# Expert indices of groups 1 and 2 worked out between the head steps of the next group's attention

## The chip, the cores and the metric

The kernel runs on one core of one Trainium2 chip. The metric is the device time of one execution in microseconds. TensorE (PE) multiplies, VectorE (DVE) does the element work and the searches, ScalarE (ACT) the exponentials and copies, GpSimd (POOL) issues the gathers of table rows, SyncE (SP) issues all other transfers. Everything is float32.

## The reference, cut to what matters

One encoder layer over 1024 tokens of width 1024, in tiles of 128 tokens. Attention comes first (a dense branch A with 8 heads over all tokens, a windowed branch B with 8 heads), then gates, an output projection and a residual sum. After that comes a feed-forward part that picks experts by product keys:

```python
q = (xn @ wq).reshape(bsz, s, PEER_HEADS, 2, PEER_DQ // 2)
sc = jnp.einsum('bshcd,hcnd->bshcn', q, subkeys)
s1, i1 = lax.top_k(sc[..., 0, :], PEER_TOPK)      # 16 of 128, two halves, 8 heads
s2, i2 = lax.top_k(sc[..., 1, :], PEER_TOPK)
cand = (s1[..., :, None] + s2[..., None, :]).reshape(...)
top_s, ci = lax.top_k(cand, PEER_TOPK)            # 16 of 256
e_idx = take(i1, ci // PEER_TOPK) * PEER_NKEYS + take(i2, ci % PEER_TOPK)
gates = jax.nn.softmax(top_s, axis=-1)
a = einsum('cd,chkd->chk', xk, u_tab[e_idx])      # one row of u per token and expert
w = gates * gelu(a)
out = einsum('chk,chkd->cd', w, v_tab[e_idx])     # one row of v per token and expert
```

Each token uses 8 x 16 = 128 experts of 16384. Turning `ci` into `e_idx` and `gates` is the piece that the change moves.

## The kernel before, in words

The eight token tiles are worked through in four groups of 1, 2, 2 and 3 tiles (`SIZES`). Each group has a front: queries, attention, gating, output projection, norm, and the retrieval of its experts. The last three tiles then take a dense stage: 128 blocks of 128 experts each, where PE multiplies all tokens with all experts (L912), ACT applies gelu, DVE multiplies with a gate matrix (L1479) and PE multiplies with the rows of v (L920). The first five tiles (`SLOTTED`) take a sparse way instead: 640 slots. A slot is one expert rank of one tile: POOL gathers 128 rows of u and 128 rows of v (L1567, 0.5 MB each), DVE makes a dot product (L1486), and 20 slots later (`LAG`) adds the weighted v row (L1501). Rings of five buffers for u and for v bound how far the gathers run ahead.

Slots and fronts share the engines, and their order is fixed when the program is built. Each engine has generators for the front, for the dense stage and for the slots, and `merge` runs them together: after each step of the front it takes so many slots as `SLOTS` says. `schedule` (L160) works these numbers out from `front_steps` (L138), a list of steps with their modelled PE time, DVE time and megabytes. `slots_at` gives the slots that fit beside a step for a stretching factor `lam`, and `schedule` looks for the `lam` between 1 and 8 at which 640 fit. A cap keeps slots behind the tiles whose indices are known. All engines use the same numbers, so a slot stands at the same place of every engine's program.

In `retrieve(g)` DVE first searches the top keys and pairs of all 8 heads (`top_keys`, `top_pairs`), then runs `experts_of` for each tile: four small operations split `ci` (L1412 to L1415), `pick` compares with 16 numbers, multiplies and reduces 2048 elements per partition, twice (L1403, L1407, L1408), then the index is written (L1422), the scores are shifted (L1424, L1427), ACT takes their exponential (L1117), and DVE divides by the sum (L1429 to L1431, semaphore `s_cidx`). This is the last step of a front. The next front begins on DVE with the rotation of the queries (L1223 to L1238, one rotation per tile and half of the query columns), for which ACT first clears two buffers (L999) and copies the queries out (L964, L965). Then attention goes head by head: PE multiplies scores (L763), DVE takes their maximum (L1266), ACT the exponential (L1025), PE transposes (L780), ACT copies (L1039), PE multiplies with the values (L795). Scores, probabilities and maxima are double buffered, so PE can be at most two heads ahead of DVE.

The attention bias of branch B lies in the same memory as the search results. SP reloads it (L518) after a front, when `s_cidx` says that the results have been used.

## Time and profile before

| | us |
|---|---|
| median of 3 timed runs | 3526.6 (3525.68 to 3531.89) |
| the profiled execution | 3522.88 |
| its span, first to last instruction | 3521.1 |
| PE busy | 2860.9 (81%) |
| DVE busy | 2507.7 (71%) |
| POOL busy | 1436.9 (41%) |
| ACT busy | 633.9 (18%) |
| mean granted clock of PE | 0.914 of full speed |

The page cuts the span into 40 slices of 88 us. In the first 24 of them (the fronts and the building of the gate matrix, up to 2114 us) the busiest engine changes from slice to slice; DVE stands at 7 to 9 tenths in most. In the last 16 slices (the dense stage) PE and the DMA engines stand at 9 tenths or more. A busy share says which engine has little room in a stretch; which wait ends last there is read from the rows in time order.

### The profile page before, as it was taken

How to read it: one execution, taken by the hardware profiler on the slowest of the kernel's cores; microseconds unless marked ns; L12 is line 12 of the kernel's file. 1: busy time of each engine (PE TensorE's matmuls, PEld its weight loads, DVE VectorE, ACT ScalarE, POOL GpSimd, SP SyncE). 2: the span in 40 equal slices, each digit the busy share in tenths (PEclk: the TensorE clock that was granted, in tenths of full speed). 3: DMA queues.
4: the chain of work that ended last, by engine and by line, in shares of the span. 5: the costliest groups of instructions: out<-in, count | busy, mean ns of one | idle time of the engine just before them, and what ended most of it. 6: DMA issues, size and time to landing. Idle time of an engine off the chain costs nothing.

```text
span 3521.1 us, 34409 instructions
## 1 busy us (share of the span) xinstructions
PE 2860.9 (81%) x11282; PEld 1885.5 (54%) x11282; DVE 2507.7 (71%) x5152; ACT 633.9 (18%) x1187; POOL 1436.9 (41%) x1284
## 2 busy tenths in 40 slices
PE   7877887857886749797660669989999999999995
PEld 6776666745675627555440554545454555454552
DVE  3317776798775999777799996756575666666666
ACT  2411531104411025410100550000000000000000
POOL 0000445314462136466311005645465655555553
PEclk9998999878997979898885999999999999999997
DMA  4253769738698468699741449999999999999996
GB/s 176 91 196 135 277 238 409 291 105 293 219 399 321 154 211 307 208 360 405 272 137 60 180 181 389 409 376 359 369 399 376 374 401 366 370 400 396 369 375 223
DMA packets 290189, 1018.66 MB, mean 289 GB/s; under 512 B 28963, under 2 KB 69179, under 8 KB 271836
## 3 DMA queue, kind: packets, MB, share of 16 engines
q0 software_dynamic: 184320, 671.17, 50.8%
q1 hardware_dynamic: 105692, 345.30, 26.1%
q8 instruction: 91, 1.49, 0.2%
q14 instruction: 86, 0.70, 0.1%
HBM read 978.60 MB, written 37.75 MB: 289 GB/s over the span
## 4 chain that ended last, share of the span: by engine, by line
PE 37%; DVE 13%; DMA 7%; issue 3%; SPq 1%; ACT 1%; POOL 1%; DVEq 0%; POOLq 0%; ACTq 0%
PE ps L912 17%; PE ps L920 17%; DMA wbuf<-in_peer_v_dram 3%; DVE arena L1469 2%; DMA vbuf<-in_peer_v_dram,idx 2%; DVE hcur L1501 2%; DVE arena L1466 1%; DVE ubuf L1486 1%; SPq L595 1%; PE ps L903 1%; DMA kv<-in_peer_v_dram 1%; DMA ubuf<-in_peer_u_dram,idx 1%; PE ps L795 1%; PE ps L873 1%; DVE st L1266 0%
## 5 line engine op out<-in xcount | busy, mean ns | idle before, releaser
L1567 POOL DMA_INDIRECT ubuf<-in_peer_u_dram,idx x640 | 764.8, 1195 | 1717.4 <-DVE a L1486 1206.4
L1501 DVE SCALAR_TENSOR_TENSOR hcur<-vbuf,w,hcur 128x1024 f32<-128x1024 f32 x640 | 823.7, 1287 | 56.1 <-DMA vbuf<-in_peer_v_dram,idx 52.9
L1486 DVE CUSTOM_DVE_ANT_0 ubuf<-ubuf,xn 128x1024 f32<-128x1024 f32 x640 | 780.2, 1220 | 47.2 <-DMA ubuf<-in_peer_u_dram,idx 42.8
L1567 POOL DMA_INDIRECT vbuf<-in_peer_v_dram,idx x640 | 671.9, 1050 | 339.5 <-issue 190.8
L912 PE MATMUL ps<-qxT,wbuf 128*128 128x384 f32 x1376 | 466.9, 494 | 23.5 <-DMA wbuf<-in_peer_v_dram 22.1
L912 PEld LDWEIGHTS ps<-qxT,wbuf 128*128 128x128 f32 x1376 | 265.4, 193 | 229.6 <-issue 46.8
L920 PE MATMUL ps<-wbuf,arena 128*128 128x512 f32 x780 | 345.3, 592 | 2.4 <-DVE arena L1479 2.4
L873 PE MATMUL ps<-qxT,wbuf 128*128 128x256 f32 (+2 forms) x1024 | 250.8, 402 | 19.0 <-DMA gwide<-in_skt_dram 18.3
L832 PE MATMUL ps<-gwide,wbuf 128*128 128x256 f32 (+2 forms) x1024 | 243.6, 393 | 2.7 <-ACT oT L1048 2.7
L920 PEld LDWEIGHTS ps<-wbuf,arena 128*128 128x128 f32 x780 | 148.1, 190 | 175.9 <-issue 156.4
L912 PE MATMUL ps<-qxT,kv 128*128 128x384 f32 x672 | 225.4, 489 | 11.0 <-DMA kv<-in_peer_v_dram 11.0
L873 PEld LDWEIGHTS ps<-qxT,wbuf 128*128 128x128 f32 x1024 | 185.5, 205 | 68.1 <-DMA gwide<-in_skt_dram 20.6
L832 PEld LDWEIGHTS ps<-gwide,wbuf 128*128 128x128 f32 x1024 | 183.9, 200 | 54.5 <-ACT oT L1048 4.3
L1139 ACT ACTIVATE arena<-ps 128x384 f32<-128x384 f32 x86 | 42.2, 491 | 845.5 <-PE ps L912 845.5
L912 PEld LDWEIGHTS ps<-qxT,kv 128*128 128x128 f32 x672 | 128.4, 191 | 110.2 <-issue 21.1
L903 PE MATMUL ps<-arena 128*128 128x128 f32 x768 | 121.9, 312 | 66.4 <-DVE arena L1469 66.3
L795 PE MATMUL ps<-kv,arena 128*128 128x64 f32 x1376 | 171.3, 273 | 2.3 <-ACT arena L1043 2.3
L795 PEld LDWEIGHTS ps<-kv,arena 128*128 128x128 f32 x1376 | 167.0, 195 | 2.9 <-ACT arena L1043 2.9
L849 PE MATMUL ps<-wbuf,gwide 128*128 128x256 f32 x512 | 120.6, 400 | 56.9 <-DMA wbuf<-in_wpk_dram 34.8
L903 PEld LDWEIGHTS ps<-arena 128*128 128x128 f32 x768 | 107.8, 219 | 80.8 <-issue 80.8
L838 PE MATMUL ps<-oT,wbuf 128*128 128x256 f32 (+2 forms) x512 | 125.8, 390 | 30.4 <-DMA wbuf<-in_wpk_dram 30.4
L763 PE MATMUL ps<-kv,qxT 128*128 128x512 f32 x256 | 133.4, 650 | 11.5 <-ACT qxT L990 11.5
(187 smaller groups left out, 3277.5 us busy)
## 6 DMA issues: line engine op xcount, KB each, us to landing
wbuf<-in_wpk_dram SPq DMA_DIRECT2D x114, 1024.0 KB, 8.0
wbuf<-in_ut_dram SPq DMA_DIRECT2D x86, 512.0 KB, 6.8
wbuf<-in_peer_v_dram SPq DMA_DIRECT2D x86, 512.0 KB, 9.4
kv<-in_ut_dram SPq DMA_DIRECT2D x42, 512.0 KB, 6.9
kv<-in_peer_v_dram SPq DMA_DIRECT2D x42, 512.0 KB, 9.3
g_scratch<-kv SPq DMA_DIRECT2D x16, 1024.0 KB, 3.8
gwide<-g_scratch SPq DMA_DIRECT2D x4, 3072.0 KB, 42.6
arena<-g_scratch SPq DMA_DIRECT2D x4, 3072.0 KB, 38.6
```

Source lines behind the costliest of these rows:

```text
L763: ins = pe.matmul(ps[:, 6 * (a % 2) + b, :], q, kaT[:, b * 512:(b + 1) * 512], start=True, stop=True)
L795: ins = pe.matmul(ps[:, 4 + tile % 2, (n % NH) * HD:(n % NH + 1) * HD], pt[:, (b - lo) * P:(b - lo + 1) * P], vab[:, b, kind * P + half * ...
L832: ins = pe.matmul(o[:, 0:n * P], w[:, k, cols], nT[:, k, 0:n * P], start=k == 0, stop=k == DK - 1)
L838: ins = pe.matmul(o[:, 0:n * P], w[:, 4 * br + k, cols], oT[:, 4 * br + k, 0:n * P], start=k == 0, stop=k == 3)
L849: ins = pe.matmul(o[:, 0:WC], mixT[:, k, tt * P:(tt + 1) * P], w[:, k, :], start=k == 0, stop=k == DK - 1)
L873: ins = pe.matmul(o[:, 0:n * P], w[:, k, (i % 2) * P:(i % 2 + 1) * P], qxT[:, k, 0:n * P], start=k == 0, stop=k == DK - 1)
L903: ins = pe.matmul(o[:, k * P:(k + 1) * P], e2[:, q % 2, k, :], e1[:, q % 2, k, :], start=True, stop=True)
L912: ins = pe.matmul(ps[:, 4 + b % 2, 0:DT], w[:, k, :], qxT[:, k, 0:DT], start=k == 0, stop=k == DK - 1)
L920: ins = pe.matmul(ps[:, DBANK[tt] + j, :], pw[b % 3][:, tt * P:(tt + 1) * P], v[:, j * 512:(j + 1) * 512], start=b == 0, stop=b == NB - 1)
L1486: dve.tensor_tensor_reduce(ubuf[n % NU][:], ubuf[n % NU][:], xn[:, b, :], 1.0, 0.0, ALU.mult, ALU.add, a16[:, n // TOPK % 2, k:k + 1]).the ...
L1501: dve.scalar_tensor_tensor(out=h, in0=vbuf[n % NV][:], scalar=w16[:, n // TOPK % 2, n % TOPK:n % TOPK + 1], in1=h, op0=ALU.mult, op1=ALU.a ...
L1567: pool.indirect_dma_start(rows[n % ring][:], None, table[:, :], bass.IndirectOffsetOnAxis(indices[:, n:n + 1], 0)).then_inc(landed[n % rin ...
```

## The change

`experts_of` of groups 1 and 2 is no longer the end of their own front. It is cut into ten pieces (five per tile) and put into the first ten half steps (five head steps) of the next group's attention on DVE. Groups 0 and 3 stay as they were. With it:

- the scratch of the moved work lies in `oT` and not in `arena`, which attention uses by then; ACT writes to `oT` only after `s_cidx`;
- ACT's exponential of the scores (`gate_exps`) stands between attention's exponentials;
- a semaphore `s_found` tells ACT that the searches are done, so that it may clear the buffers for the next queries;
- SP reloads the bias from inside the front, behind the query weights;
- the table of steps loses the eight `expert` steps of groups 1 and 2, and ten `scores a` steps of groups 2 and 3 get 3.5 us of DVE time more. So the slots are spread anew: before, 81, 82, 129 and 348 stand in the fronts of groups 1, 2, 3 and in the dense stage; now 80, 77, 126 and 357.

```diff
@@ front_steps, schedule
+def deferred(g):
+    return 0 < g < GROUPS - 1
...
-    out += [("scores a", 2.0, 0.8, 0.1)] * (2 * n * NH) + [("scores b", 0.8, 0.45, 0.1)] * (2 * n * NH) + [("end", 1.0, 0.3, 0.0)] * 4
+    late = 5 * SIZES[g - 1] if g and deferred(g - 1) else 0
+    out += [("scores a", 2.0, 0.8 + (3.5 if i < late else 0.0), 0.1) for i in range(2 * n * NH)]
+    out += [("scores b", 0.8, 0.45, 0.1)] * (2 * n * NH) + [("end", 1.0, 0.3, 0.0)] * 4
...
-    out += [("expert", 0.0, 4.3, 0.0)] * (4 * n)
+    if not deferred(g):
+        out += [("expert", 0.0, 4.3, 0.0)] * (4 * n)
...
+            heads += k == "scores a"
+            known = i + 1 if not deferred(i) or heads >= 2 * NH else i
+            upto = min(int(spent + 1e-6), SL * sum(SIZES[:known]), total)
@@ SP, front
-                for _ in range(NPAIR + 2 * (2 * NH * n + 2)):
+                for i in range(NPAIR + 2 * (2 * NH * n + 2)):
+                    if g and i == NPAIR + 2 * NH:
+                        load_bias(g)
                     yield
@@ ACT
                     wait_full(act, ("sc", g - 1, 2 * NH - 1))
+                    act.wait_ge(s_found, g)
...
+                    if 2 * i % 5 == 3 and 2 * i // 5 < late:
+                        gate_exps(g - 1, 2 * i // 5)
...
+                        if late and i == NH + 3:
+                            act.wait_ge(s_cidx, FIRST[g])
                         out_copy(*steps[i - 4])
@@ DVE
             def attention(g):
                 steps = list(attention_steps(g))
+                late = late_experts(g - 1) if g and deferred(g - 1) else iter(())
                 for i in range(len(steps) + 2):
                     if i < len(steps):
                         maxes(*steps[i])
+                    next(late, None)
                     yield
                     if i >= 2 and (i - 1) % NH == 0:
                         outputs(*steps[i - 2])
+                    next(late, None)
+                    yield
+
+            def late_experts(g):
+                for b in range(2):
+                    dve.wait_ge(s_hs[b], 16 * len(range(b, FIRST[g + 1], 2)))
+                for tt in range(SIZES[g]):
+                    yield from experts_of(g, tt, pick_late)
                     yield
...
+                dve.nop(nofuse=True).then_inc(s_found, 1)
+                if deferred(g):
+                    return
                 for tt in range(SIZES[g]):
-                    yield from experts_of(g, tt)
+                    yield from experts_of(g, tt, pick_here)
```

The order of DVE's instructions shows the first place. Before, at the end of the front of group 1, this stands behind the last search (L1398); L1486 and L1501 are a slot:

```order
L1398 MAX_INDEX arena<-arena 128x8 x2
L1412 TENSOR_SCALAR arena<-arena 128x128
L1413 CAST arena<-arena 128x128
L1414 TENSOR_SCALAR arena<-arena 128x128
L1415 CAST arena<-arena 128x128
L1403 TENSOR_TENSOR arena<-arena,iota 128x2048
L1407 TENSOR_TENSOR arena<-arena 128x2048
L1408 TENSOR_REDUCE arena<-arena 128x128
L1486 ISA ubuf,a<-ubuf,xn 128x1024
L1486 ISA a 128x1
L1501 SCALAR_TENSOR_TENSOR hcur<-vbuf,w,hcur 128x1024
```

Now the same work stands in group 2's attention, where L1296 is the maximum of a head (L1266 before) and L1443, L1447, L1448 are the pick:

```order
L1296 TENSOR_REDUCE st<-ps 128x1
L1297 TENSOR_SCALAR st<-st 128x1
L1453 TENSOR_SCALAR oT<-arena 128x128
L1454 CAST oT<-oT 128x128
L1455 TENSOR_SCALAR oT<-arena 128x128
L1456 CAST oT<-oT 128x128
L1443 TENSOR_TENSOR oT<-oT,iota 128x2048
L1447 TENSOR_TENSOR oT<-oT,arena 128x2048
L1448 TENSOR_REDUCE oT<-oT 128x128
L1296 TENSOR_REDUCE st<-ps 128x1
L1297 TENSOR_SCALAR st<-st 128x1
```

The pick moved from behind the search to between the maxima of the first two heads; the first five head steps of group 2 hold two slots where they held six, those of group 3 three where they held six.

The second place is the end of the program on DVE. Before, behind the last product with the gate matrix (L1479) there are only the 20 last v rows:

```order
L1479 TENSOR_TENSOR arena<-arena 128x384
L1501 SCALAR_TENSOR_TENSOR hcur<-vbuf,w,hcur 128x1024 x2
L1492 TENSOR_TENSOR w<-gates,ga 128x16
L1501 SCALAR_TENSOR_TENSOR hcur<-vbuf,w,hcur 128x1024 x18
L1511 TENSOR_SCALAR st<-st 128x1
```

Now whole slots follow it (L1523 is that product, L1530 the dot product, L1545 the v row):

```order
L1523 TENSOR_TENSOR arena<-arena 128x384
L1530 ISA ubuf,a<-ubuf,xn 128x1024
L1530 ISA a 128x1
L1545 SCALAR_TENSOR_TENSOR hcur<-vbuf,w,hcur 128x1024
L1530 ISA ubuf,a<-ubuf,xn 128x1024
L1530 ISA a 128x1
L1545 SCALAR_TENSOR_TENSOR hcur<-vbuf,w,hcur 128x1024
```

Six slots stand there in all, and the 20 last v rows come behind them. The last two steps of the dense stage held no slot before and hold three each now.

## Rows read from the trace of the kernel before

**Rows 1.** DVE at the end of front 1, in order of time: start, us, instruction

```profile
754.51 0.23 DVE L1412 TENSOR_SCALAR arena<-arena 128x128 uint32<-128x128 uint32 x1
...
762.53 1.22 DVE L1486 CUSTOM_DVE_ANT_0 ubuf<-ubuf,xn 128x1024 f32<-128x1024 f32 x1
...
764.88 2.28 DVE L1403 TENSOR_TENSOR arena<-arena,iota 128x2048 f32<-128x2048 f32 x1
...
793.12 0.29 DVE L1431 TENSOR_TENSOR gates<-arena 128x128 f32<-128x128 f32 x1
```

**Rows 2.** The same stretch on ACT and PE; in brackets idle time before and releaser

```profile
792.55 2.12 ACT L999 ACTIVATE qxT<-ident 64x1024 f32<-64x1024 f32 x2
...
797.48 9.66 PE L741 MATMUL ps<-gwide,wbuf 128*128 128x256 f32 x32 [38.06 <-ACT arena L965]
```

**Rows 3.** DVE from the first rotation to the sixth maximum of group 2

```profile
797.44 0.42 DVE L1223 TENSOR_REDUCE hst<-arena 128x4 f32<-128x256 f32 x1 [4.03 <-ACT arena L965]
...
819.52 1.21 DVE L1486 CUSTOM_DVE_ANT_0 ubuf<-ubuf,xn 128x1024 f32<-128x1024 f32 x1
...
821.86 1.25 DVE L1486 CUSTOM_DVE_ANT_0 ubuf<-ubuf,xn 128x1024 f32<-128x1024 f32 x1
...
829.04 1.21 DVE L1266 TENSOR_REDUCE st<-ps 128x1 f32<-128x1024 f32 x1
...
851.13 1.21 DVE L1266 TENSOR_REDUCE st<-ps 128x1 f32<-128x1024 f32 x1
```

**Rows 4.** Engines by stretch: us, busy (count) each, PEclk, DMA share, GB/s

```profile
754.00:793.50 39.50, 5.42 (x26) 4.42 (x24) 37.63 (x41) 4.35 (x6) 6.26 (x4) 0.60 0.18 53
829.00:837.00 8.00, 5.27 (x14) 3.14 (x15) 7.51 (x11) 3.31 (x5) 6.07 (x7) 0.57 1.00 360
837.00:897.00 60.00, 57.28 (x367) 43.71 (x366) 56.37 (x78) 30.06 (x41) 34.94 (x34) 1.00 0.87 302
1930.00:2113.00 183.00, 121.74 (x768) 107.78 (x768) 176.53 (x505) 99.13 (x95) 17.42 (x16) 0.89 0.48 179
2150.00:2300.00 150.00, 149.24 (x407) 76.95 (x406) 111.99 (x145) 7.19 (x16) 98.11 (x86) 1.00 1.03 408
3000.00:3467.00 467.00, 458.96 (x1242) 236.60 (x1241) 302.60 (x406) 26.16 (x57) 260.70 (x233) 0.99 0.97 373
```

**Rows 5.** Group 3: DVE and ACT from the last search to the sixth maximum

```profile
1220.25 0.23 DVE L1412 TENSOR_SCALAR arena<-arena 128x128 uint32<-128x128 uint32 x1
...
1256.28 2.97 ACT L999 ACTIVATE qxT<-ident 64x1536 f32<-64x1536 f32 x2
...
1256.84 0.29 DVE L1431 TENSOR_TENSOR gates<-arena 128x128 f32<-128x128 f32 x1
...
1262.80 0.42 DVE L1223 TENSOR_REDUCE hst<-arena 128x4 f32<-128x256 f32 x1 [3.12 <-ACT arena L965]
...
1308.66 1.21 DVE L1266 TENSOR_REDUCE st<-ps 128x1 f32<-128x1024 f32 x1
...
1331.71 1.22 DVE L1266 TENSOR_REDUCE st<-ps 128x1 f32<-128x1024 f32 x1 [1.11 <-PE ps L763]
```

**Rows 6.** PE's head steps in group 2, at the lower and at the full clock

```profile
833.49 3.49 PE L763 MATMUL ps<-kv,qxT 128*128 128x512 f32 x4
836.82 1.04 PE L780 MATMUL ps<-ident,arena 128*128 128x128 f32 x8
...
839.42 1.94 PE L763 MATMUL ps<-kv,qxT 128*128 128x512 f32 x4
...
843.80 1.94 PE L763 MATMUL ps<-kv,qxT 128*128 128x512 f32 x4
```

**Rows 7.** PE in the dense stage: the longest of five waits for blocks

```profile
2348.78 7.12 PE L912 MATMUL ps<-qxT,kv 128*128 128x384 f32 x16 [11.01 <-DMA kv<-in_peer_v_dram]
```

**Rows 8.** The end: last product on DVE, last v rows

```profile
3467.52 0.56 DVE L1479 TENSOR_TENSOR arena<-arena 128x384 f32<-128x384 f32 x1 [2.73 <-ACT arena L1139]
...
3497.62 2.67 DVE L1501 SCALAR_TENSOR_TENSOR hcur<-vbuf,w,hcur 128x1024 f32<-128x1024 f32 x2 [0.93 <-DMA vbuf<-in_peer_v_dram,idx]
```

More of the change, by code:

```diff
@@ L172, in schedule @@
     for i, steps in enumerate(stages):
-        counts = []
+        counts, heads = [], 0
         for k, *c in steps:
@@ L296, in encoder_kernel @@
         sums = arena[:, 1984:1992]
+        spare = oT[:, :, :].rearrange("p k n -> p (k n)")
+        pick_here = (onehot, cia, cib, ciu, eia, eib, sums)
+        pick_late = (spare[:, 0:2048].rearrange("p (n a) -> p n a", a=16), spare[:, 2048:2176], spare[:, 2176:2304], spare[:, 2304:2432].bitcast(U32),
+                     spare[:, 2432:2560], spare[:, 2560:2688], spare[:, 2688:2696])
         skT = mixT.rearrange("p k n -> p (k n)")[:, 0:2 * NH * P].rearrange("p (h n) -> p h n", n=P)
@@ L347, in encoder_kernel @@
         s_cidx = sem("s_cidx")
+        s_found = sem("s_found")
         s_gsh = sem("s_gsh")
@@ L584, in front @@
                         yield
-                for _ in range(4 * n):
+                for _ in range(0 if deferred(g) else 4 * n):
                     yield
@@ L653, in _ @@
                 merge(g, front(g), slots)
-                if g + 1 < GROUPS:
-                    load_bias(g + 1)
             merge(GROUPS, dense(), slots)
@@ L1052, in attention @@
                 steps = list(attention_steps(g))
+                late = SIZES[g - 1] if g and deferred(g - 1) else 0
                 for i in range(len(steps) + 2):
@@ L1058, in attention @@
                         prob_copy(*steps[i - 1])
+                    if (2 * i + 1) % 5 == 3 and (2 * i + 1) // 5 < late:
+                        gate_exps(g - 1, (2 * i + 1) // 5)
                     if i > 3 and (i - 3) % NH == 0:
+                        if late and i == NH + 3:
+                            act.wait_ge(s_cidx, FIRST[g])
                         out_copy(*steps[i - 4])
@@ L1112, in retrieve @@
                         yield
+                if deferred(g):
+                    return
                 for tt in range(n):
@@ L1115, in retrieve, with gate_exps @@
                         yield
-                    act.wait_ge(s_gsh, FIRST[g] + tt + 1)
-                    act.activation(top2[:, tt, :], top2[:, tt, :], ACT.Exp).then_inc(s_gex, 1)
+                    gate_exps(g, tt)
                     yield
+            def gate_exps(g, tt):
+                act.wait_ge(s_gsh, FIRST[g] + tt + 1)
+                act.activation(top2[:, tt, :], top2[:, tt, :], ACT.Exp).then_inc(s_gex, 1)
             def front(g):
@@ L1399, in top_pairs, with pick @@
                 yield
-            def pick(dst, which, c, tt):
+            def pick(dst, which, c, tt, onehot):
                 link(dve.tensor_tensor(onehot, c.unsqueeze(2).to_broadcast([P, SL, 16]),
@@ L1408, in pick, with experts_of @@
                 link(dve.tensor_reduce(dst, onehot, AX, ALU.add))
-            def experts_of(g, tt):
+            def experts_of(g, tt, scratch):
+                onehot, cia, cib, ciu, eia, eib, sums = scratch
                 T = FIRST[g] + tt
@@ L1416, in experts_of @@
                 yield
-                pick(eia, 0, cia, tt)
+                pick(eia, 0, cia, tt, onehot)
                 yield
-                pick(eib, 1, cib, tt)
+                pick(eib, 1, cib, tt, onehot)
                 yield
@@ L1423, in experts_of @@
                 t3 = top2[:, tt, :].rearrange("p (h s) -> p h s", h=NH)
-                dve.tensor_tensor(onehot[:, 0:NH, :], t3, t3[:, :, 0:1].to_broadcast([P, NH, TOPK]), ALU.subtract).then_inc(s_dve, 1)
-                chain[0] += 1
-                dve.wait_ge(s_dve, chain[0])
+                link(dve.tensor_tensor(onehot[:, 0:NH, :], t3, t3[:, :, 0:1].to_broadcast([P, NH, TOPK]), ALU.subtract))
                 dve.tensor_copy(t3, onehot[:, 0:NH, :]).then_inc(s_gsh, 1)
+                if deferred(g):
+                    yield
                 dve.wait_ge(s_gex, T + 1)
```

3 lines of the change are left out of this document (2 added, 1 removed).

## The prediction, made before the run

> **What bounds the kernel now.** I read the busy time by stretches first, then the instructions of DVE, ACT and PE in time order around the places that the change touches, then the waits in the dense stage and the end.
>
> While DVE turns search results into indices at the end of front 1, it is busy 37.63 of 39.50 us and PE 5.42 [rows 4]. PE then sits idle for 38.06 us, released by a query copy of ACT [rows 2], which itself could only start when ACT had done the last exponential of the gates and cleared two buffers. That is the hole at which the change aims. But in the attention to which the work goes there is no hole on DVE: from 837 to 897 us it is busy 56.37 of 60 us (94%) beside PE with 57.28 (95%) [rows 4]. So the stretch from the last search to the sixth maximum is one long DVE chain, before and after. What is moved along a DVE chain costs what it cost. Only two things can shorten the chain: slots that leave it, and idle time of DVE that goes.
>
> The dense stage is bound by PE: from 3000 to 3467 us PE is busy 458.96 of 467 us [rows 4]. The DMA engines stand near their limit there: 373 GB/s, against 408 in the stretch from 2150 to 2300 us, in which they catch up [rows 4]. PE loses some time to late blocks, 11.01 us in the longest of five such waits [rows 7]. The end after the last product with the gate matrix, at 3467.52 us, is a DVE chain again: 20 v rows until 3500.29 us (3497.62 + 2.67), that is 32.8 us [rows 8], then the norms.
>
> **The change part by part.**
>
> *Prices.* A slot costs DVE 2.34 us on a stretch where nothing waits (819.52 to 821.86) [rows 3]. The indices of two tiles take from 754.51 to 793.41 us, 38.9 us, with two slots in them, each 2.35 (762.53 to 764.88) [rows 1], so 34.2 us bare. In group 3 they take from 1220.25 to 1257.13 [rows 5], 36.9 us with one slot, 34.5 bare. A maximum with its scaling is about 1.4 us (1.21 plus a short operation) [rows 3]. The moved work has the same shapes and engine, so the same price; only its scratch lies elsewhere.
>
> *Into group 2.* Before, from the start of the indices to the sixth maximum: 754.51 to 851.13, 96.6 us [rows 1, 3]. Now: ACT may clear its buffers as soon as the search ends. From that clearing to the first rotation it took 797.44 - 792.55 = 4.9 us [rows 2, 3]; call it 5.0. From the first rotation to the first maximum 829.04 - 797.44 = 31.6 us, six slots and all, unchanged. Then five head steps: 5 x 1.4 = 7.0, the indices 34.2, two slots 4.7, together 45.9 us. Two waits for ACT's exponential stay about as they were. Sum 82.5 us against 96.6: 14.1 us won. The check on this: six slots fewer on the chain (two of the old tail, four of the first five head steps) are worth 14.1 us, and the rest cancels.
>
> *Into group 3.* Before 1220.25 to 1331.71, 111.5 us. Now: clearing to rotation 1262.80 - 1256.28 = 6.5 us, call it 6.6; rotation to first maximum 45.9; five head steps with 7.0 + 34.5 + three slots 7.0 = 48.5. Sum 101.0 [rows 5]. Won: 10.5 us. Together the two places win 24.6 us. PE keeps up in the five steps: its pitch at full clock is 843.80 - 839.42 = 4.4 us a step [rows 6], under the 9 us that DVE now takes.
>
> *The slots in the rest of the fronts.* Fronts 1, 2 and 3 held 81 + 82 + 129 = 292 slots, now 80 + 77 + 126 = 283. Four slots left the old tails (two of each front) and seven the ten half steps, eleven in all, so two came back to other steps. Where DVE is the chain each costs 2.3 us, where PE or the transfers are, nothing: 0 to 5 us, I take 3.
>
> *The dense stage.* It has 357 slots against 348. Six of the nine stand in the last two steps, three are spread over 128 blocks. Those three are 3 x 1.05 MB; at 408 GB/s [rows 4] they are 8 us if every byte delayed PE, and nothing if the room between 373 and 408 GB/s takes them. I take 2.
>
> *The end.* Six whole slots now stand behind the last product on DVE, which is paced by PE and does not come earlier for it. Nothing on PE is left to hide them: PE's last rows are under way while DVE has 33 us of v rows to do. At 2.34 us each they cost 14.0 us. A low bound is six more v rows at the pace of the end, 32.8 / 20 = 1.64 us, so 9.8 us, with the dot products in the waits; a high bound is 6 x 2.6 (1.05 MB at 408 GB/s) = 15.6. I take 14.
>
> *The clock.* In the late steps PE works 4.4 of 9 us. The granted clock was 0.57 at 829 to 837 us, after idle stretches of PE, and 1.00 from there on [rows 4], that is near 1.2 GHz and then 2.4 GHz. At the lower clock the score matmuls of one step took 3.49 us against 1.94 [rows 6]. In the gate matrix's building, with PE busy 121.74 of 183 us in bursts, the clock was 0.89 [rows 4]. If PE comes out of the late steps at the lower clock, its step is 1.8 times as long, 7.9 us, against DVE's pace of some 4.7, and DVE waits about 3 us in one or two steps. 0 to 6 us a group; I take 2.5 each, 5 in all. The Trainium skill (TensorE: Matmul & The Clock Gate, section HAM oscillation) warns of just this: a loop in which PE idles between bursts can fall to the lower clock each time, and every burst starts cold. By the rule all five late steps and the first one after run cold; the row at 829 us agrees with the rule, the row of the building stage only in part.
>
> *Bias, waits, weights.* SP's bias load (eight transfers) now waits inside the front, with nothing but the gates' weights behind it, and four chunks of these are loaded before. It can start at the end of the late work, eleven head steps before branch B needs it in group 2: 11 x 4.4 = 48 us. Nothing for it. Its cost if that cover were gone would be the load's few microseconds. The weights that used to wait behind the bias come earlier; PE didn't wait for them there, so nothing either. ACT's wait before writing `oT` stands at the eleventh step, and the late work is over at the fifth.
>
> *Sum.* -24.6 + 3 + 2 + 14 + 5 = -0.6 us on the profiled execution of 3522.9, so 3522.3. The median of the timed runs is 3.7 us above that execution, so 3526.0.
>
> **The rivals.**
>
> *A, faster: the clock stays up and the returns are small.* The price of the clock is 0, the two extra slots hide, the dense stage absorbs its three, and the end costs 9.8: -24.6 + 9.8 = -15, so 3511. For it: DVE reads scores that PE finished long before, and PE's pitch of 4.4 us is under DVE's. Against: at the end the u rows must be gathered too, so that the waits of the v rows, in which the dot products would hide, grow with them.
>
> *B, much faster: the regimes really interleave.* The Trainium skill (Perfetto Trace Analysis, section Optimization Strategy) says that where the most contended engine changes from stage to stage, interleaving the stages can pay. As a mechanism here: the index work would fill idle time of DVE in attention, so that it costs nothing beyond PE's pace. Five head steps would then take 5 x 4.4 = 22 us instead of 46 and 48, another 50 us won, so 3476. Against it stands the 94% of DVE in that very attention [rows 4]; it would need slots to leave the attention, and only seven do.
>
> *C, slower: PE leaves the late steps cold and becomes the bound.* Place: head steps six to eight of groups 2 and 3. Each cold step costs 7.9 - 4.7 = 3.2 us, and PE's chain of two heads starts empty, another 4.4. Three cold steps in both groups are 2 x (3 x 3.2 + 4.4) = 28 us instead of the 5 taken, minus what slots DVE does meanwhile; half of that, 14, leaves 3535. It decides from about two cold steps on. For it speaks the 0.57 at 829 us; against it that the clock was back at 1.00 within three steps there, while DVE was busy 7.51 of 8.00 us [rows 4].
>
> *D: the moved indices come too late for the gathers.* The first gather with an index of group 1 is slot 128, some 48 slots into front 2, in the gates' stage; the indices are done in attention's fifth step. It can't bind unless the plan is misread. Its price would be the five buffers of a ring, 5 x 2.34 = 12 us a group.
>
> **How the numbers follow.** Forecast (the gain in the fronts is eaten by the end and small returns): 0.52. A: 0.26. B: 0.03. C: 0.18. D: 0.01. A measurement of this kernel can tell about 0.2% (7 us) from no change. Faster by more than that: A, B, and nothing of the forecast, 0.29. Slower: C, D, and a little of the forecast (both extra slots, 8 us in the dense stage, 16 at the end come to +9), 0.21. Within it 0.50. The unknown costs at their low ends give -24.6 + 9.8 = -15, at their high ends -24.6 + 5 + 8 + 15.6 + 12 = +16. So the range is 3510 to 3541; B lies outside it.
>
> **What would show it.** Right: PE's idle of 38 us before the last query matmuls of group 2, and its like in group 3, are under 10 us; the sixth maximum of group 2 comes 14 us earlier after the last search, that of group 3 10 us; the late steps take 46 and 48 us with DVE over 95% busy; the dense stage keeps its length; between the last product on DVE and the last v row there are 47 us instead of 33. Wrong: the five late steps under 35 us (B); a clock of 0.6 and waits of DVE for L763's scores after the fifth step (C); an end under 43 us (A); waits of DVE for blocks' products or PE for blocks that grow by more than 8 us in the dense stage, which no term here foresees.

## The result, and the profile after

Six timed runs of the changed kernel gave a median of 3542.47 us (3535.71 to 3546.10), six of the kernel before 3526.14 us (3523.15 to 3531.89). The ratio is 1.0041, with a 95% interval of 1.0026 to 1.0056: slower by 0.4%, about 14 us, where no change was forecast, and just above the range. The profiled executions lie 23.2 us apart: that of the changed kernel, 3546.10 us, is the highest of its runs, and that of the kernel before, 3522.88 us, lies below all six of its timed ones. Of the 23.2 us some 9 are therefore chance.

The head of the page after, its counts of busy time and its bytes:

```profile
span 3544.3 us, 34420 instructions
PE 2890.9 (82%) x11282; PEld 1908.8 (54%) x11282; DVE 2505.7 (71%) x5152; ACT 626.9 (18%) x1182; POOL 1435.2 (40%) x1284
HBM read 978.60 MB, written 37.75 MB: 287 GB/s over the span
```

**Where the work went to, the change did what it says.** DVE of the changed kernel in time order, from the last search of front 1 to the first maximum after the late steps in group 2, and the same in group 3 (start, us, instruction, and in brackets idle time before it with its releaser):

```profile
764.76 0.42 DVE L1438 FIND_INDEX8 arena<-arena 128x8 uint32<-128x256 f32 x1
770.17 0.42 DVE L1253 TENSOR_REDUCE hst<-arena 128x4 f32<-128x256 f32 x1 [5.00 <-ACT arena L982]
...
801.20 1.21 DVE L1296 TENSOR_REDUCE st<-ps 128x1 f32<-128x1024 f32 x1
...
846.72 1.22 DVE L1296 TENSOR_REDUCE st<-ps 128x1 f32<-128x1024 f32 x1
...
855.65 1.23 DVE L1296 TENSOR_REDUCE st<-ps 128x1 f32<-128x1024 f32 x1 [5.19 <-PE ps L778]
...
1223.53 0.42 DVE L1438 FIND_INDEX8 arena<-arena 128x8 uint32<-128x256 f32 x1
...
1275.92 1.21 DVE L1296 TENSOR_REDUCE st<-ps 128x1 f32<-128x1024 f32 x1
...
1323.79 1.22 DVE L1296 TENSOR_REDUCE st<-ps 128x1 f32<-128x1024 f32 x1
...
1330.38 1.23 DVE L1296 TENSOR_REDUCE st<-ps 128x1 f32<-128x1024 f32 x1 [2.84 <-PE ps L778]
```

From the end of the last search (765.18) to the sixth maximum it is 81.5 us, against 96.6 before [rows 1, 3]. In group 3 it is 1323.79 - 1223.95 = 99.8, against 111.5 [rows 5]. PE's idle time of 38.06 us before the query matmuls [rows 2] has shrunk to 0.79. The wait for DVE's rotation behind them stood in the kernel before too, with 7.58 us:

```profile
770.29 7.14 PE L756 MATMUL ps<-gwide,wbuf 128*128 128x256 f32 x32 [0.79 <-ACT arena L982]
786.91 1.97 PE L763 MATMUL ps<-ident,arena 128*128 128x128 f32 x8 [9.48 <-DVE arena L1268]
```

In group 3 the same wait shrank from 39.70 to 1.49 us.

**Then some of it is given back.** At the end of the late steps DVE waits for PE's scores, 5.19 us in group 2 and 2.84 in group 3 (the rows above). The stretches of the changed kernel around that place (us, busy time and count of PE, weight loads, DVE, ACT and POOL, granted clock, DMA share, GB/s):

```profile
815.00:846.00 31.00, 21.66 (x83) 15.96 (x81) 29.56 (x34) 6.24 (x11) 4.35 (x4) 0.67 0.15 45
846.00:856.00 10.00, 9.15 (x31) 7.01 (x32) 4.68 (x9) 2.92 (x4) 2.17 (x2) 0.50 0.96 326
856.00:900.00 44.00, 40.66 (x257) 30.57 (x256) 40.59 (x57) 22.79 (x31) 25.07 (x23) 1.00 0.76 259
```

While DVE was busy 29.56 of 31 us, PE was busy 21.66; right behind it the granted clock is 0.50, the level of 1.2 GHz, PE is the busy engine (9.15 of 10 us) and DVE the idle one (4.68). Over 856 to 900 us the clock is 1.00 again, the level of 2.4 GHz.

**The dense stage and the end cost more than the fronts won.** The stage from the first block matmul to the last product with the gate matrix, of the kernel before:

```profile
2114.50:3467.50 1353.00, 1317.42 (x3550) 679.27 (x3551) 879.95 (x1171) 73.83 (x161) 766.14 (x675) 0.99 0.98 379
```

and of the changed kernel, with PE's waits in it:

```profile
2108.10:3475.80 1367.70, 1318.86 (x3550) 679.67 (x3551) 885.54 (x1181) 72.86 (x159) 768.75 (x685) 0.98 0.98 378
```

```profile
2131.82 7.68 PE L937 MATMUL ps<-wbuf,arena 128*128 128x512 f32 x12 [8.03 <-DVE arena L1523]
...
2345.87 8.18 PE L929 MATMUL ps<-qxT,kv 128*128 128x384 f32 x16 [10.49 <-DMA kv<-in_peer_v_dram]
...
2524.03 7.85 PE L929 MATMUL ps<-qxT,wbuf 128*128 128x384 f32 x16 [10.18 <-DMA wbuf<-in_peer_v_dram]
...
3037.55 7.09 PE L929 MATMUL ps<-qxT,wbuf 128*128 128x384 f32 x16 [10.75 <-DMA wbuf<-in_peer_v_dram]
```

PE has the same work in both, 1317 and 1319 us; the stage is 14.7 us longer because PE stands longer: 48.8 us against 35.6. Most of that standing is for blocks that come late, the kind of wait of [rows 7]: 40.8 us by the page, against 33.1 before. The other part of the growth is the wait for the first product, 8.03 us against 2.43. The DMA share is 0.98 in both and the rate 379 and 378 GB/s.

The long waits have a place. SP also loads the gate matrix, in pieces of 3 MB, one for every 16 blocks (changed kernel: count, size of one, median us from issue to landing):

```profile
gwide<-g_scratch SPq DMA_DIRECT2D x4, 3072.0 KB, 41.2
arena<-g_scratch SPq DMA_DIRECT2D x4, 3072.0 KB, 39.3
```

SP issues three of them at 2295.03, 2473.49 and 2986.44 us, and PE's three waits of over 10 us begin about 40 us and end about 51 us behind these. In the kernel before, the four waits of over 5 us end 46 to 51 us behind such an issue. That the pieces cause the waits is read from this order in time alone; no run moved them. The end, from the last product to the last v row, answers to [rows 8]:

```profile
3475.80 0.56 DVE L1523 TENSOR_TENSOR arena<-arena 128x384 f32<-128x384 f32 x1 [2.73 <-ACT arena L1169]
3476.27 1.22 DVE L1530 CUSTOM_DVE_ANT_0 ubuf<-ubuf,xn 128x1024 f32<-128x1024 f32 x1
...
3520.84 2.67 DVE L1545 SCALAR_TENSOR_TENSOR hcur<-vbuf,w,hcur 128x1024 f32<-128x1024 f32 x2 [0.53 <-DMA vbuf<-in_peer_v_dram,idx]
```

It is 47.7 us (3475.80 to 3523.51) against 32.8. Behind the product a dot product stands first, where before the v rows came at once.

The balance of the two profiled executions, us:

| stretch | before | after | difference |
|---|---|---|---|
| to the last search of front 1 | 754.5 | 765.2 | +10.7 |
| to the end of branch A's attention, group 2 | 143.2 | 134.8 | -8.4 |
| rest of front 2 | 322.6 | 324.0 | +1.4 |
| to the end of branch A's attention, group 3 | 196.3 | 188.7 | -7.6 |
| rest of front 3, gate matrix | 698.0 | 695.4 | -2.6 |
| dense stage | 1353.0 | 1367.7 | +14.7 |
| last product to last v row | 32.8 | 47.7 | +14.9 |
| norms and what follows | 20.8 | 20.8 | 0 |

### The profile page after: what moved, and what is told of

Same layout as the page of the kernel before. It is cut to its first block and busy times, and to the rows that moved or that the text cites. A ratio compares the mean times of both kernels' runs of the same rounds, so it can differ in the third digit from the quotient of the medians.

```text
span 3544.3 us, 34420 instructions
## 1 busy us (share of the span) xinstructions
PE 2890.9 (82%) x11282; PEld 1908.8 (54%) x11282; DVE 2505.7 (71%) x5152; ACT 626.9 (18%) x1182; POOL 1435.2 (40%) x1284
## 3 DMA queue, kind: packets, MB, share of 16 engines
q8 instruction: 91, 1.49, 0.2%
## 5 line engine op out<-in xcount | busy, mean ns | idle before, releaser
L1611 POOL DMA_INDIRECT ubuf<-in_peer_u_dram,idx x640 | 776.7, 1214 | 1765.9 <-DVE a L1530 1266.1
L1545 DVE SCALAR_TENSOR_TENSOR hcur<-vbuf,w,hcur 128x1024 f32<-128x1024 f32 x640 | 823.3, 1286 | 52.3 <-DMA vbuf<-in_peer_v_dram,idx 50.0
L1530 DVE CUSTOM_DVE_ANT_0 ubuf<-ubuf,xn 128x1024 f32<-128x1024 f32 x640 | 779.4, 1219 | 40.1 <-DMA ubuf<-in_peer_u_dram,idx 39.5
L1611 POOL DMA_INDIRECT vbuf<-in_peer_v_dram,idx x640 | 658.2, 1028 | 315.6 <-issue 194.6
L888 PEld LDWEIGHTS ps<-qxT,wbuf 128*128 128x128 f32 x1024 | 184.3, 204 | 63.0 <-DMA gwide<-in_skt_dram 14.7
L810 PE MATMUL ps<-kv,arena 128*128 128x64 f32 x1376 | 182.5, 285 | 2.3 <-ACT arena L1061 2.3
L810 PEld LDWEIGHTS ps<-kv,arena 128*128 128x128 f32 x1376 | 178.6, 206 | 3.0 <-ACT arena L1061 3.0
L778 PE MATMUL ps<-kv,qxT 128*128 128x512 f32 x256 | 143.0, 690 | 16.0 <-ACT qxT L1007 16.0
```

What stands on the lines that cost most here:

```text
L778: ins = pe.matmul(ps[:, 6 * (a % 2) + b, :], q, kaT[:, b * 512:(b + 1) * 512], start=True, stop=True)
L810: ins = pe.matmul(ps[:, 4 + tile % 2, (n % NH) * HD:(n % NH + 1) * HD], pt[:, (b - lo) * P:(b - lo + 1) * P], vab[:, b, kind * P + half * ...
L888: ins = pe.matmul(o[:, 0:n * P], w[:, k, (i % 2) * P:(i % 2 + 1) * P], qxT[:, k, 0:n * P], start=k == 0, stop=k == DK - 1)
L1530: dve.tensor_tensor_reduce(ubuf[n % NU][:], ubuf[n % NU][:], xn[:, b, :], 1.0, 0.0, ALU.mult, ALU.add, a16[:, n // TOPK % 2, k:k + 1]).the ...
L1545: dve.scalar_tensor_tensor(out=h, in0=vbuf[n % NV][:], scalar=w16[:, n // TOPK % 2, n % TOPK:n % TOPK + 1], in1=h, op0=ALU.mult, op1=ALU.a ...
L1611: pool.indirect_dma_start(rows[n % ring][:], None, table[:, :], bass.IndirectOffsetOnAxis(indices[:, n:n + 1], 0)).then_inc(landed[n % rin ...
```

## The experiments

Two things were changed at once: the order of the index work, and the plan, that is how many slots stand in each step (before 81, 82, 129 and 348 in the fronts and the dense stage, after 80, 77, 126 and 357). The questions were whether the loss is the end's six whole slots or the dense stage's bytes, whether the order by itself costs something, and whether there is a plan that keeps the gain. Beside each kernel the kernel before was run again; its medians in the three sittings were 3529.09, 3528.43 and 3530.47 us, and single runs lay between 3510 and 3543. So differences under some 5 us of a median, and under some 10 us of a profiled front, say little.

### Six slots at the end of the kernel before

```diff
 SLOTS = schedule()                    # kernel before
+for i in (117, 133, 150, 166, 181, 198):
+    SLOTS[3][i] -= 1
+SLOTS[3][224] += 3
+SLOTS[3][225] += 3
```

> The kernel before, with one slot less in each of six steps spread over the dense stage and three slots each in its last two steps (before: none). Theory End (whole slots behind the last product on DVE are hidden by nothing): the stretch from the last product to the last v row grows from 32.8 to about 47 us and the kernel is 14 us slower, less up to 4 us that the relieved dense stage gives back: +10 to +14. Rival (the dot products hide in the waits of the v rows): +5 to +9. Rival Dense (the dense stage is so short of DMA rate that each slot taken from it gives 2.6 us): 14 - 15, no change.

Measured: ratio 1.0038 [1.0022, 1.0055], median 3541.04 us. DVE at its end:

```profile
3469.25 0.56 DVE L1485 TENSOR_TENSOR arena<-arena 128x384 f32<-128x384 f32 x1 [2.72 <-ACT arena L1145]
3469.73 1.22 DVE L1492 CUSTOM_DVE_ANT_0 ubuf<-ubuf,xn 128x1024 f32<-128x1024 f32 x1
...
3514.71 2.67 DVE L1507 SCALAR_TENSOR_TENSOR hcur<-vbuf,w,hcur 128x1024 f32<-128x1024 f32 x2 [0.30 <-DMA vbuf<-in_peer_v_dram,idx]
```

The end is 48.1 us long, 15.3 more than before, or 2.55 us a slot. The dot products did not hide in the waits of the v rows. The six that left the blocks gave back 4.5 us there (1348.5 against 1353.0). So six slots at the end cost the kernel before nearly as much as the whole change did, with the order untouched.

### The six slots of the end spread over the blocks

```diff
 SLOTS = schedule()                    # changed kernel
+for i in (105, 126, 148, 170, 191, 210):
+    SLOTS[3][i] += 1
+SLOTS[3][224] = SLOTS[3][225] = 0
```

> The changed kernel, with the six slots of the last two steps of the dense stage spread over six earlier steps of it. Theory End: 14 us come back at the end and the dense stage loses little (0 to 6 us): about 3532, 8 to 14 us below the changed kernel. Rival Dense (each slot in the dense stage costs its bytes, 1.05 MB at 408 GB/s = 2.6 us): 14 back, 15 lost, no change against the changed kernel, 3542.

Measured: ratio 1.0033 [1.0020, 1.0046], median 3543.17 us, no better than the changed kernel. The end is back at 32.3 us, and the dense stage has grown to 1389.4:

```profile
2103.50:3492.90 1389.40, 1321.64 (x3550) 681.89 (x3551) 902.49 (x1199) 72.78 (x160) 788.45 (x693) 0.97 0.98 376
```

```profile
2341.85 7.89 PE L934 MATMUL ps<-qxT,kv 128*128 128x384 f32 x16 [11.18 <-DMA kv<-in_peer_v_dram]
...
2520.67 7.24 PE L934 MATMUL ps<-qxT,wbuf 128*128 128x384 f32 x16 [11.13 <-DMA wbuf<-in_peer_v_dram]
...
2698.34 7.15 PE L934 MATMUL ps<-qxT,wbuf 128*128 128x384 f32 x16 [10.63 <-DMA wbuf<-in_peer_v_dram]
...
2870.77 7.97 PE L934 MATMUL ps<-qxT,kv 128*128 128x384 f32 x16 [5.49 <-DMA kv<-in_peer_v_dram]
...
3049.07 7.57 PE L934 MATMUL ps<-qxT,wbuf 128*128 128x384 f32 x16 [10.53 <-DMA wbuf<-in_peer_v_dram]
```

15.4 us less at the end, 21.7 more in the blocks. The 8 to 14 us that theory End expected did not come; rival Dense had the time right. With nine more slots behind the fronts it makes no difference worth having where the six stand. (With 348 it did: the run before this one lost 13 us by moving six from the blocks to the end.) PE now waits 49 us in five places for blocks.

### The order alone, and the plan alone

```diff
-SLOTS = schedule()                    # changed kernel
+SLOTS = [...]                         # the counts of the kernel before: 81, 82, 129, 348,
+                                      # the four beside the old indices at the last searches
```

> The changed kernel's order, with the slots of the kernel before at every step (81, 82, 129, 348; the two that stood beside the indices at the end of fronts 1 and 2 now stand in the last search steps). No slot is displaced. Theory Chain (the index work costs on DVE in attention what it cost behind the search): 0 us won by the move, 8 lost by PE's lower clock after it (5.2 and 2.8 us of waiting seen in the changed kernel): 3526 to 3534. Rival Interleave (the move itself hides work under PE): 10 us or more below the kernel before, under 3516. Rival Order (the move itself, by SP's or ACT's new order, slows the gates and the dense stage): the same 3542 as the changed kernel.

Measured: ratio 1.0001 [0.9988, 1.0014], median 3531.53 us. DVE in group 2, the last search, the first and the sixth maximum:

```profile
762.25 0.42 DVE L1440 FIND_INDEX8 arena<-arena 128x8 uint32<-128x256 f32 x1
...
799.33 1.21 DVE L1298 TENSOR_REDUCE st<-ps 128x1 f32<-128x1024 f32 x1
...
854.51 1.22 DVE L1298 TENSOR_REDUCE st<-ps 128x1 f32<-128x1024 f32 x1
```

From the end of the search (762.67) to the sixth maximum it is 91.8 us, 4.8 less than before: the two slots that left the tail, and nothing else. The sixth maximum has no wait for PE in front of it; with the slots left in the late steps DVE, not PE, is the later one there. The seventh waits 2.11 us, where that of the changed kernel waits 5.19, and the granted clock is 0.52 over 846 to 860 us. At the end of attention A 3.6 us are left (139.6 against 143.2), and in group 3 4.6 (191.7 against 196.3). So of the 8 us that the lower clock was expected to cost, about 1 is seen.

```diff
-SLOTS = schedule()                    # kernel before
+SLOTS = [...]                         # the counts of the changed kernel: 80, 77, 126, 357,
+                                      # none beside the indices
```

> The kernel before in its own order, with the slots of the changed kernel at every step (80, 77, 126, 357; none beside the indices). Theory Displacement (the lengthening comes from the slots that leave the fronts and come back in the dense stage and behind it): the chain gets 25 us shorter in the fronts as with the change, the end 14 longer, the dense stage as in the changed kernel, and no cold start: 3530 to 3540. Rival Order: the displacement costs little and this kernel stays at 3526 or below.

Measured: ratio 1.0066 [1.0052, 1.0081], median 3553.42 us. DVE at the head steps of group 2, in which the plan has left fewer slots while the indices are done already:

```profile
838.07 1.23 DVE L1268 TENSOR_REDUCE st<-ps 128x1 f32<-128x1024 f32 x1 [2.75 <-PE ps L765]
...
842.45 1.23 DVE L1268 TENSOR_REDUCE st<-ps 128x1 f32<-128x1024 f32 x1 [2.97 <-PE ps L765]
...
851.21 1.23 DVE L1268 TENSOR_REDUCE st<-ps 128x1 f32<-128x1024 f32 x1 [2.97 <-PE ps L765]
```

They follow at PE's pitch of 4.4 us (838.07 to 842.45), and DVE waits for PE: slots that leave these steps are worth nothing more there. The expectation of 3530 to 3540 us missed by this: the two places win 3.7 and 0.4 us and not 25. The four corners side by side, from the profiled executions, with the stretch up to the last search of front 1 left out since it varies by itself:

| kernel | fronts 2 and 3, gate matrix | dense stage and end | both |
|---|---|---|---|
| before | 1360.0 | 1385.8 | 2745.8 |
| order alone | 1357.3 | 1388.7 | 2746.0 |
| plan alone | 1352.9 | 1410.5 | 2763.4 |
| both: the changed kernel | 1342.9 | 1415.4 | 2758.3 |

The two parts help each other in the fronts: 2.7 and 7.1 us apart, 17.1 together. But the plan pays for it behind them with 25 to 27 us (1410.5 against 1385.8, 1415.4 against 1388.7). These are single executions. That of the plan alone, 3546.45 us, is the lowest of its six runs and that of the changed kernel the highest of its six, so the table makes the plan alone look some 7 us too good and the changed kernel some 4 us too bad. The ratios of the timed runs, 1.0066 and 1.0041, put the plan alone last; their intervals just overlap.

### The late first product

```diff
 SLOTS = schedule()                    # changed kernel
+SLOTS[3][96], SLOTS[3][98] = 2, 3
```

> The changed kernel with one slot moved by two steps: the first step of the dense stage's blocks holds two slots as in the kernel before, the third step three. Theory First product (the third slot stands before the first product with the gate matrix while the gathers are at the DMA limit, so PE waits for it: 8.0 us against 2.4 in the kernel before): that wait falls to about 3 us and the kernel is 4 to 6 us faster than the changed one. Rival (the wait comes from the order of the transfers, not from this slot): no change.

Measured: ratio 1.0031 [1.0016, 1.0046]. PE's wait for the first product of the stage:

```profile
2128.56 7.10 PE L940 MATMUL ps<-wbuf,arena 128*128 128x512 f32 x12 [5.76 <-DVE arena L1526]
```

The wait fell from 8.03 to 5.76 us, not to 3, and the stage stayed at 1367.8 (1367.7 with the wait of 8.03). The 4 to 6 us that the theory expected did not come. But 2.3 us less of this wait is under what stages with equal counts differ by, so the run doesn't show whether such a wait costs anything ahead of later waits for blocks.

### The nine slots back in the fronts

```diff
 SLOTS = schedule()                    # changed kernel
+SLOTS[3] = [...]                      # dense counts of the kernel before, 348
+# first: +3 on the "scores b" steps of group 2, +6 on those of group 3
```

> The changed kernel with the dense stage of the kernel before, slot for slot (348, none in the last two steps); the nine slots go to steps of branch B's attention, three in group 2 and six in group 3, where DVE is busy 34 of 48 us. Theory Displacement: the 15 us of the end and the 12 of the dense stage come back and the nine slots cost 0 to 12 us there: 3517 to 3530, that is 0 to 10 below the kernel before. Rival (the fronts are a single DVE chain everywhere, as my prediction priced it): nine slots cost 9 x 2.35 = 21, so 3536.

Measured: ratio 1.0010 [0.9993, 1.0027]. Against the changed kernel the rest of front 2 is 5.8 us longer (329.8 against 324.0) and that of front 3 up to its last search 14.1 (460.0 against 445.9): 20 us for nine slots, 2.2 us each, close to the 2.35 of a full DVE chain. The expected 0 to 12 us were too low and the rival's price was right.

```diff
 SLOTS = schedule()                    # changed kernel
+SLOTS[3] = [...]                      # dense counts of the kernel before, 348
+# second: +2, +3, +4 on the first twenty search steps of groups 1, 2, 3
```

> As the run before it, with the nine slots on the first search steps of groups 1 to 3 (two, three, four), where PE is busy 44.8 of 46 us and DVE 35.6. Theory Displacement: hidden behind PE, 3515 to 3525. Rival (DVE's searches there are already late for PE): each costs 2.35, 3536.

Measured: ratio 1.0004 [0.9991, 1.0017]. In the search steps the seven slots of groups 2 and 3 cost 5.9 us (2.6 and 3.3 against the changed kernel), 0.8 us each, in this one execution, and the dense stage and the end are back at 1385.3 us. The median of 3527.26 us lies above the expected 3515 to 3525: the changed order with this plan ties with the kernel before.

### Nine slots out of the dense stage, in either order

```diff
 SLOTS = schedule()                    # kernel before
+SLOTS[3] = [...]                      # 339: nine steps of three slots get two
+# +2, +3, +4 on early search steps of groups 1, 2, 3
```

> The kernel before in its own order, with nine slots taken from the dense stage (339 left) and put on the first search steps of groups 1 to 3. If what counts is only where slots stand, and not the move, this gains too: the dense stage gave 4 us per slot back above 340 and under 1 below it, so -5 to -8 there, 0 to +21 in the fronts. Theory Displacement: 0 to -8 against the kernel before. It tells whether a gain of the two runs before it is due to the move (then they are well below this one).

Measured: ratio 0.9982 [0.9967, 0.9997], median 3521.19 us, the only one of eleven versions with all the work in them whose interval lies under 1, and just so; it was measured in one sitting. Its dense stage, and PE's waits for blocks in it:

```profile
2128.40:3463.10 1334.70, 1318.63 (x3550) 679.72 (x3551) 855.57 (x1144) 72.56 (x159) 730.17 (x657) 0.99 0.98 377
```

```profile
2355.09 7.12 PE L914 MATMUL ps<-qxT,kv 128*128 128x384 f32 x16 [2.38 <-DMA kv<-in_peer_v_dram]
...
2691.36 8.20 PE L914 MATMUL ps<-qxT,wbuf 128*128 128x384 f32 x16 [4.38 <-DMA wbuf<-in_peer_v_dram]
...
2863.21 7.12 PE L914 MATMUL ps<-qxT,kv 128*128 128x384 f32 x16 [3.85 <-DMA kv<-in_peer_v_dram]
```

With 331 slots in the block steps the waits sum to 10.6 us, with 349 to 49; PE's own work is the same within 3 us. The two extremes differ by 54.7 us for 18 slots, 3.0 us each. The blocks gave back 18.3 us for nine slots, more than the 5 to 8 expected. The gain is small all the same, because the slots cost something where they went, too: the rest of fronts 2 and 3 grew by 4.9 and 6.4 us (327.5 against 322.6, 453.6 against 447.2), 1.6 us for each of seven, on the same steps on which the run before this one paid 0.8.

```diff
 SLOTS = schedule()                    # changed kernel
+SLOTS[3] = [...]                      # 339
+# +4, +6, +8 on the first 26 search steps of groups 1, 2, 3
```

> The changed kernel with 339 slots in the dense stage and the eighteen on early search steps of groups 1 to 3 (four, six, eight). From the runs so far: blocks 1335 (3 us per slot below 1353), end 33, the fronts 0.7 to 1.4 us per slot on those steps: 3527 - 19 + 9 to 13 = 3517 to 3521. If the early search steps are full by then, each of the last nine costs 2.35 and it is 3529.

Measured: ratio 0.9992 [0.9976, 1.0007], median 3527.71 us. The dense stage is 1334.1 us, the same as with the other order. But the fronts took eighteen more slots than the changed kernel's, and the rest of front 3 alone grew from 445.9 to 462.7 us. With front 2 it is 25.4 us for fourteen slots, 1.8 each, so the expected 3517 to 3521 us were not reached. The changed order doesn't beat the kernel before with the same plan behind it.

```diff
 SLOTS = schedule()                    # kernel before
+SLOTS[3] = [...]                      # 330: eighteen steps of three slots get two
+# +4, +6, +8 on search steps of groups 1, 2, 3
```

> The kernel before in its own order with 330 slots in the dense stage and eighteen on the early search steps. Blocks at PE's pace can't go much under 128 x 10.31 = 1320: 1322 to 1330, 5 to 12 us below the nine-slot version, against 9 x 0.7 to 9 x 2.35 in the fronts: 3518 to 3530. If the move is worth 8 us once slots stand well, the changed order with as many slots in its fronts is below this one.

Measured: ratio 1.0083 [1.0062, 1.0104]. The expectation of 3518 to 3530 us missed by far: the median is 3557.86. The dense stage begins 43 us later than before (2157.52). Of these 15.6 stood there at the last search of front 1 already, with four more slots, and how much of them is chance can't be told; the rest of fronts 2 and 3 took 25.5 us for fourteen slots, 1.8 each. The stage is 1343.3 us long, no shorter than with nine out. So slots on the search steps cost 0.8 to 1.8 us each by the four runs, and the dense stage shortens only down to some 331.

### Is it DVE's work on the slots, or their rows?

Both kernels leave out part of the computation: from slot 292 on, the dot product and the scaled v row are formed over 128 of 1024 columns. The rows are fetched in full.

```diff
+W = D if t * SL + n < 292 else P
-dve.tensor_tensor_reduce(ubuf[n % NU][:], ubuf[n % NU][:], xn[:, b, :], ...
+dve.tensor_tensor_reduce(ubuf[n % NU][:, 0:W], ubuf[n % NU][:, 0:W], xn[:, b, 0:W], ...
-h = hcur[:, b, :]
+h = hcur[:, b, 0:W]
```

> The changed kernel with its last six slots spread over the dense stage (349 slots in the blocks), and from slot 292 on the dot product and the v row on DVE cover 128 of 1024 columns (that part of the result is left out); the gathers move the same bytes. Blocks took 1389 us with whole slots. Theory Bytes (a slot more in the dense stage costs its transfers): still 1380 to 1390 us from the first block to the last product. Rival DVE time (a slot more delays the product with the gate matrix that stands behind it, and so PE): the slots are about 2 us thinner, and the blocks fall to 1345 to 1360.

> The kernel before with the same thin slots from slot 292 on. Blocks took 1353 us with whole slots. Theory Bytes: 1345 to 1355, so that the difference of 36 us between 349 and 340 slots in the blocks stays with thin slots, 30 or more. Rival DVE time: the difference vanishes, both under 1350.

Measured: with 357 slots (on the kernel with the end's six spread) 3538.76 us, ratio 1.0024 [1.0008, 1.0040]; with 348 (on the kernel before) 3498.80 us, ratio 0.9928 [0.9903, 0.9953], from three runs. The dense stage with 357 slots:

```profile
2105.40:3490.80 1385.40, 1321.16 (x3550) 680.65 (x3551) 270.92 (x1197) 72.69 (x160) 663.10 (x693) 0.98 0.98 377
```

and with 348:

```profile
2114.20:3462.20 1348.00, 1319.72 (x3550) 679.84 (x3551) 254.85 (x1169) 73.58 (x161) 641.09 (x674) 0.99 0.99 381
```

DVE's busy time fell from 902 and 880 us to 271 and 255, and the stages kept their lengths, 1385.4 and 1348.0 against 1389.4 and 1353.0. The difference between them, 37.4 us for nine slots, stayed too (36.4 with full work). So in the dense stage a slot costs by its rows, not by its arithmetic on DVE; POOL's work of issuing the gathers is still in both and isn't told apart from the transfers. One thing doesn't fit. Of the three runs with 348 thin slots the profiled one took 3512.02 us, the two others 3498.59 and 3498.80, and where these 13 us went no trace shows. So the stages above are those of one execution each. The rate agrees: share 0.98 or 0.99 and 376 to 381 GB/s in every kernel down to 331 slots. Rate times length gives 503 MB for 331 slots (377 x 1334.7) and 522 MB for 349 (376 x 1389.4), 19 MB more for 18 slots of 1.05 MB.

## Why the prediction missed

| step | predicted | measured on the profiled executions |
|---|---|---|
| place in group 2 | 96.6 to 82.5 | 81.5 |
| late steps there | 45.9 | 45.5 |
| place in group 3 | 111.5 to 101.0 | 99.8 |
| late steps there | 48.5 | 47.9 |
| clock and its like | +5 | +10.8 |
| slots in the rest of the fronts | +3 | +9.5, mostly front 1 |
| dense stage | +2 | +14.7 (by means of several kernels 10.7) |
| end | +14 | +14.9 |

**The two places: right.** They won 15.1 and 11.7 us, 26.8 against 24.6 forecast, and by the mechanism given: slots leave a full DVE chain. The order alone confirms the working: with only the tail's two slots gone the place in group 2 won 4.8 us, with the four of the head steps gone too 15.1, so the moved work itself cancels, as the text had it. And B fell: the late steps took 45.5 and 47.9 us, not 22.

**The clock: right in kind, half in size.** By the end of attention A the gains of 26.8 have become 8.4 + 7.6 = 16.0. The 10.8 us that went lie within the 0 to 12 given; 5 was taken. Of them 8.0 are the two waits shown above. The waits of 5.19 and 2.84 us and the granted clock of 0.50 are rival C's mechanism at a third of its price: one cold step and not three, with full clock from 856 us on. With the order alone the clock is as low there (0.52 over 846 to 860 us), but the seventh maximum of group 2 waits only 2.11 us, and none waits as much as 1 us at that place in group 3: with the slots left in the late steps DVE is late enough to hide most of it. The rule on HAM oscillation in the Trainium skill (TensorE: Matmul & The Clock Gate), that a PE with idle time between its bursts can start each burst at the lower clock, has the trace's agreement here: PE was busy 21.66 of 31 us, and the clock behind it was 0.50. The reading of it in the prediction, that all the late steps run cold, is borne out in part, with a mean of 0.67 over 815 to 846 us.

**Slots in the rest of the fronts: can't be told.** Front 1 came 10.7 us later. With the order of after, six executions that have 80 or 81 slots there ended its search at 761.4 to 765.2 us, with the order of before four ended at 754.5 to 764.4. The means are 4 us apart; the run's own variation is as large as the term. Fronts 2 and 3 beyond the two places moved by +1.4 and -2.6 us.

**The dense stage: this step failed.** It is the term that was mis-sized: the prediction took 2 us for three slots, between nothing "if the room between 373 and 408 GB/s takes them" and 8 us for their bytes. Its text put it as "The dense stage is bound by PE". The runs show no such room. 408 GB/s in [rows 4] is a stretch of 150 us at share 1.03, not what the stage sustains. Over 1330 to 1390 us of stage the rate is 376 to 381 GB/s at a share of 0.98 or 0.99 with any number of slots from 331 to 349, while PE's idle time in it goes from 16 us (331 slots) over 36 (340) and 49 (343 and the end's six) to 68 (349). The DMA share of 0.97 stood in the very row that was read. The runs with thin slots show that it is the fetching of the rows, POOL's issuing included, and not DVE's work on them. Three slots at 3.0 us are 9.1 of the 14.7 us. The other 5.6 lie within what executions with equal counts differ by: four kernels with 340 took 1353.0 to 1359.0, three with 343 and six took 1362.9 to 1367.8. The means, 1355.4 and 1366.1, are 10.7 apart, and that too is more than the 8 us that the prediction gave as the term's high end.

**The end: right**, 14.9 against 14, and shown by its own experiment on the kernel before (15.3). A, which needed an end under 43 us and a stage that absorbs its three slots, had neither.

**The sum.** The measured terms -26.8 + 10.8 + 14.7 + 14.9 give +13.6, and the timed runs say about +14. That the two agree so well is partly luck: with the 9.5 us of the rest of the fronts the sum is the 23.1 of the profiled executions, of which some 9 are chance, and chance need not sit in that one term. As far as it can be told, the miss is the dense stage's 12.7 us beyond its term, with 5.8 of the clock's against 2.2 more won at the places. The mistake was to price the three slots that the blocks took as if that stage had room. At the end and, over the span of the runs, in the blocks a slot costs 2.5 to 3 us, more than the 2.3 that it had cost on DVE's chain. The range was also drawn tighter than the prediction's own costs: at their high ends they give +16 us, which on the median of 3526.6 is 3542.6, and the range ended at 3541. The Trainium skill (Perfetto Trace Analysis, section Optimization Strategy) says that interleaving stages with different busiest engines may pay. Here PE's hole of 38 us did close, but DVE, the engine whose work was interleaved, was full on both sides (37.63 of 39.50 us and 94%), and the order alone is worth 1.0001 [0.9988, 1.0014].

**What stays open.** Whether some 4 us of front 1 belong to the change; why each slot costs 3.0 us over the span of 18, where 1.05 MB at the stage's rate of 377 GB/s are 2.8, and yet the six that left the blocks of the kernel before, for its end, only 4.5 us together; and why with 322 slots the dense stage is no shorter than with 331, though PE still stands for 25 us in it and the rate is down to 368 GB/s; and what the stage would do if its 3 MB pieces of the gate matrix came in smaller parts.

## What to carry to other kernels

When a change frees a stretch by pushing filler work elsewhere, price the filler where it lands, in that stage's own scarce resource: here a slot was 2.3 us of DVE in the fronts and 3.0 us of transfers in the dense stage, so a gain of 17 us in the fronts came back as a loss of 30. Read room in the transfers from the share over the whole stage and from how the waits for blocks grow, not from the best rate of a short stretch; a PE that is busy 97% of a stage can still be paced by late blocks. Look, too, at what else is under way when the waits come; here the long ones stood behind transfers of 3 MB. And test the order and the counts apart: nine slots moved from the dense stage to early search steps, at 0.8 to 1.8 us each, gave 0.9982 [0.9967, 0.9997] on the kernel before, and the order alone 1.0001.

## What the runs showed of the hardware

The length of a stage in which PE is busy 95% and more followed the slots fetched in it at 3.0 us for 1.05 MB over the span from 331 to 349 slots, 1334.7 to 1389.4 us, though not evenly from count to count. PE's work stayed at 1314 to 1322 us, and with DVE's cut to 255 and 271 us the stage was only 4 to 5 us shorter. Below 331 slots it got no shorter. Two executions with the same instructions up to there ended the search of front 1 at 754.5 and 764.4 us, 10 us apart, more than most terms of such a sum.
